# Products of constants, and the mark that begins them, left out where TensorE would stand

## The edit

All three calls of `keep_warm` are taken out, with the function; and with them the copy to `ranked_mark` on VectorE, its semaphore and TensorE's wait for it.

```diff
-        ranked_mark = sb("ranked_mark", [128, 1])
...
-        shift_ready, ranked = sem("shift_ready"), sem("ranked")
+        shift_ready = sem("shift_ready")
...
-            def keep_warm(count):
-
-                for _ in range(count):
-                    nc.tensor.matmul(PS[:, 7, :], ones[:, :], x[:, 0, 0:N], start=True, stop=True)
-
...
                         last = section_turn(bank, s)
-                        if args == (0, 0):
-                            last.then_inc(filled, 1)
-                            keep_warm(2)
-                            return
...
                 elif kind == "slotT":
-                    pe.wait_ge(ranked, 1 + l)
-                    keep_warm(2)
                     pe.wait_ge(slots_ready, 1 + l)
...
             def mixture(l):
-                keep_warm(3)
                 turn_rows(l, 0)
...
                     chain(v.max(top, src))
-                    if r == rounds - 3:
-                        v.tensor_copy(ranked_mark[:, :], minus_half[:, :]).then_inc(ranked, 1)
```

## What the kernel has to compute

```python
def expert_choice_moe(h, router_w, wg, wu, wd):
    b, n, d = h.shape
    cap = CAPACITY_FACTOR * n // N_EXPERTS
    aff = jax.nn.softmax((h @ router_w).astype(jnp.float32), axis=-1)
    gate, idx = lax.top_k(aff.swapaxes(1, 2), cap)
    xs = jax.vmap(lambda hb, ib: hb[ib])(h, idx)
    a = jnp.einsum('becd,edf->becf', xs, wg)
    u = jnp.einsum('becd,edf->becf', xs, wu)
    y = jnp.einsum('becf,efd->becd', jax.nn.silu(a) * u, wd) * gate[..., None].astype(h.dtype)
    return jax.vmap(lambda yb, ib: jnp.zeros((n, d), h.dtype).at[ib.reshape(-1)].add(yb.reshape(-1, d)))(y, idx)

...
    for l in range(DEPTH):
        m = jax.nn.silu(c) @ ada_w[l] + ada_b[l]
...
        x = x + g1 * y
        h2 = modulate(rms_norm(x, norm2_g[l]), sh2, sc2)
        x = x + g2 * expert_choice_moe(h2, router_w[l], exp_wg[l], exp_wu[l], exp_wd[l])
```

## The kernel as it stood

| what | before |
|---|---|
| median of 3 runs | 1512.83 us (1512.82 to 1514.57) |
| the profiled execution, its own time | 1512.35 us |
| its span | 1510.5 us |
| mean granted clock of TensorE | 0.981 |
| TensorE busy (matmul) | 1390.6 us, 92% |
| VectorE busy | 479.8 us, 32% |
| read from HBM, mean over the span | 492.99 MB, 331 GB/s |

### Profiler output for the unedited kernel

The page is one execution under the profiler, slowest core; times in us unless marked ns, Lnnn a source line. Parts: engine busy times, 40 slices in busy tenths (PEclk is TensorE's granted clock), DMA queues, the critical chain, the costliest instruction groups (busy, mean ns, idle before and its releaser), DMA issues.

```text
span 1510.5 us, 14488 instructions
## 1 busy us (share of the span) xinstructions
PE 1390.6 (92%) x5729; PEld 577.3 (38%) x5729; DVE 479.8 (32%) x924; ACT 224.8 (15%) x460; POOL 70.9 (5%) x155
## 2 busy tenths in 40 slices
PE   5999999979999989889989999997999998898996
PEld 3555555544333333233324444453433332332332
DVE  2436677351122122112113565634121221121113
ACT  3244331111001001000003121221100010000001
POOL 1010000000000000000001200000000000000001
PEclk9999999989999999999999999998999999999999
DMA  9837801689999999999998115649999999999995
GB/s 347 342 112 255 316 1 61 246 307 354 423 426 427 426 428 426 428 426 426 421 407 316 50 62 181 251 174 352 383 430 424 428 424 428 426 428 427 423 422 210
DMA packets 75866, 500.19 MB, mean 331 GB/s; under 512 B 8424, under 2 KB 9471, under 8 KB 45342
## 3 DMA queue, kind: packets, MB, share of 16 engines
q1 hardware_dynamic: 70142, 485.64, 78.8%
q0 software_dynamic: 2304, 8.39, 1.4%
q10 hardware_dynamic: 3360, 5.29, 1.0%
HBM read 492.99 MB, written 6.31 MB: 331 GB/s over the span
## 4 chain that ended last, share of the span: by engine, by line
PE 61%; DMA 31%; DVE 5%; issue 1%; SPq 1%; ACT 1%; POOL 0%; POOLq 0%; DVEq 0%; ACTq 0%
PE PS L1181 26%; DMA ring<-in_exp_wd_dram 12%; PE PS L974 7%; DMA ring<-in_exp_wg_dram 4%; DMA arena<-in_exp_wg_dram 4%; DMA ring<-in_exp_wu_dram 4%; PE PS L1213 4%; DMA hT<-in_exp_wu_dram 4%; PE PS L819 4%; PE PS L1008 4%; PE PS L768 3%; PE PS L1052 2%; PE PS L902 2%; DMA ring<-in_ada_w_dram 2%; PE PS L1073 1%
## 5 line engine op out<-in xcount | busy, mean ns | idle before, releaser
L1181 PE MATMUL PS<-ring,arena 128*64 128x512 f32 x2144 | 564.4, 603 | 41.4 <-DMA ring<-in_exp_wd_dram 22.3
L1181 PEld LDWEIGHTS PS<-ring,arena 128*64 128x64 f32 x2144 | 179.2, 138 | 363.3 <-issue 337.5
L1181 PE MATMUL PS<-arena 128*64 128x512 f32 x464 | 208.0, 595 | 5.5 <-DMA hT<-in_exp_wg_dram 3.7
L1960 DVE TENSOR_TENSOR x<-x,PS 128x512 f32<-128x512 f32 x128 | 87.8, 687 | 352.2 <-PE PS L1213 352.2
L1213 PE MATMUL PS<-arena 128*128 128x512 f32 x256 | 138.8, 631 | 3.7 <-DVE arena L1993 3.2
L1181 PE MATMUL PS<-hT,arena 128*64 128x512 f32 x288 | 130.4, 602 | 8.0 <-DMA arena<-in_exp_wd_dram 6.9
L974 PE MATMUL PS<-ring,hT 128*128 128x512 f32 x256 | 114.3, 602 | 0.3 <-DVE hT L1790 0.3
L1993 DVE SCALAR_TENSOR_TENSOR arena<-PS,arena,g_row 128x512 f32<-128x512 f32 x32 | 22.6, 746 | 237.4 <-PE PS L1181 237.4
L1181 PEld LDWEIGHTS PS<-arena 128*64 128x64 f32 x464 | 61.1, 137 | 73.7 <-issue 73.7
L1497 ACT ACTIVATE arena<-PS 128x512 f32<-128x512 f32 x32 | 17.4, 594 | 480.8 <-PE PS L1181 480.8
L1181 PE MATMUL PS<-xn,arena 128*64 128x512 f32 x152 | 70.9, 609 | 2.5 <-DVE arena L1982 1.5
(11 more groups left out here) (202 smaller groups left out, 1173.5 us busy)
## 6 DMA issues: line engine op xcount, KB each, us to landing
ring<-in_exp_wg_dram SPq DMA_DIRECT2D x46, 2048.0 KB, 29.8
ring<-in_exp_wd_dram SPq DMA_DIRECT2D x46, 2048.0 KB, 26.8
ring<-in_exp_wu_dram SPq DMA_DIRECT2D x42, 2048.0 KB, 24.2
ring<-in_ada_w_dram SPq DMA_DIRECT2D x24, 2048.0 KB, 12.3
arena<-in_exp_wg_dram SPq DMA_DIRECT2D x10, 2048.0 KB, 20.0
hT<-in_exp_wu_dram SPq DMA_DIRECT2D x10, 2048.0 KB, 29.0
arena<-in_exp_wu_dram SPq DMA_DIRECT2D x6, 2048.0 KB, 30.6
ring<-in_conv_w_pw_dram SPq DMA_DIRECT2D x6, 2048.0 KB, 20.9
```

What stands on the lines that cost most here:

```text
L1181: last = nc.tensor.matmul(PS[64 * e:64 * e + 64, bank + half, :], lhs[:, k, 64 * e:64 * e + 64], w[e][:, half * N:(half + 1) * N], start=k ...
L1960: v.tensor_tensor(part, part, PS[:, 6 + i % 2, :], ALU.add).then_inc(scat_added, 1)
```

## A guess before measuring

The ranking on VectorE and the gather end TensorE's waits, so the cost is a lower clock afterwards: two layers, 2 x (1.2 + 0.5 - 0.1) = 3.2 us slower, giving 1516.0 us, range 1512.7 to 1519.5.

## Timing with the edit

The edit hardly moved the run time (+0.34%).

| what | before | after |
|---|---|---|
| median of 6 runs, taken together | 1513.41 us (1512.06 to 1515.69) | 1518.6 us (1516.15 to 1522.98) |
| ratio to before, 95% interval | | 1.0034 (1.0021 to 1.0048) |
| the profiled execution, its own time | 1512.35 us | 1518.65 us |
| its span | 1510.5 us | 1516.8 us |
| mean granted clock of TensorE | 0.981 | 0.969 |

The kernel became slower by 0.34%, about 5.2 us.

What follows compares the result with a forecast made beforehand.

Steps and rivals of the forecast that it cites:

- the products filled waits that others end: Routing to experts, layer 0: products fill 1.95 us of the ranking wait, 3.72 of the gather wait; removal frees no time there.
- the clock would fall and the experts begin at the lower level: TensorE, idle 7.5 us then some 4.5 us without the products, was to begin the expert products at a lower granted clock.
- the start of the experts would lose 1.2 us a layer, 1.7 at most: Expert products from 345.10 us in layer 0: an estimated 0.8 to 1.7 us lost, entered as 1.2 a layer.
- the small products and turns around the gather would lose about 0.5 us a layer: Small products and turns around the gather, on the path: 0.2 to 0.8 us more lost, entered as 0.5 a layer.
- the mark's copy would give 0.1 us a layer: The mark's copy on VectorE, about 0.1 us a layer, was all that would leave the path.
- the delay would pass on to the end, and not be taken up by queued loads: Loads wait for buffers the expert products free, so delay passes on; if queued loads absorb it instead, 1512.6 us.
- the products at the start were worth nothing: At the kernel's start, the 2 removed products precede work that ends in a wait for a weight load: worth nothing.

## Afterwards

### Why the prediction was right, and where its sum was short

The main cause of the slower time is TensorE's clock at the start of the experts. Without the products of constants TensorE was idle about 7 us in the ranking and over 4 us during the gather, the granted clock stood at 0.50 (1.2 GHz) when the experts began, and the first 128 expert instructions took 30.53 and 29.80 us instead of 27.70 in each layer: 4.93 us in all. The spans of these two profiles differ by 6.3 us, the medians of the measured times by 5.2. The kernel with the same products shrunk to one column, mark and waits untouched, lost the same way (1521.37 us beside 1513.19, its first 128 instructions 29.67 and 30.66 us). With the wide products and the mark put back in both layers it was back at 1513.98 us, with 27.70 in both.

Point by point:

- That the products filled waits that others end, so that taking them out frees nothing: right. Before, the ranking and the gather ended TensorE's two waits; after, they still do, and the waits are longer by about what the products had filled.
- That the clock would fall and the experts begin at the lower level: right, in both layers. The Trainium skill, in "TensorE: Matmul & The Clock Gate" (Part 1: The HAM clock gate), says that "the default state is throttled, and activity releases the throttle". The traces here agree, in the kernel after: 0.50 from the idle ranking on, and 1.00 only after the experts had kept TensorE busy from 345.05 to about 351 us.
- That the start of the experts would lose 1.2 us a layer, 1.7 at most: too small. It lost 2.83 and 2.10 us, and over both layers of the three kernels whose experts began slow (this one, the one with one-column products, the one with products in the ranking alone), 1.89 to 2.96. The estimate was taken from the start of the convolution products, where the clock was 0.57 over one 4-us stretch; here it had been at 0.50 long before the experts began, and stayed there for nearly 6 us of dense products in layer 0. This term was the one mis-sized.
- That the small products and turns around the gather would lose about 0.5 us a layer: from the turned ranks to the experts it was 10.27 - 9.41 = 0.86 us and 10.60 - 9.88 = 0.72 us, a little more. The turns of the gathered rows took 1.95 us instead of 1.16; they begin when the rows are in, and all that follows waits for them.
- That the mark's copy would give 0.1 us a layer: not seen. From the turned affinities to the turned ranks it was 335.69 - 322.21 = 13.48 us before and 334.78 - 321.26 = 13.52 us after.
- That the delay would pass on to the end, and not be taken up by queued loads: right. The 2.78 us by which the second piece of expert work was late were still there at the first wait for a load, 120 us on. Up to there TensorE's products and the copies between them were the chain, with one wait of 0.2 us for a load. The loads were late as well: the first behind the experts' start was issued 2.78 us later, and they ran dry for a while (82 GB/s from 349 to 351 us, where it had been 432). From 390 to 500 us the kernels read 428 GB/s before and 427 after, so the loads did not catch up either.
- That the products at the start were worth nothing: nothing was measured. With only those out the ratio was 0.9998, though its interval, 0.9977 to 1.002, could hide 3 us. Where they stood the clock was 1.00 with them and without, from 16 to 98 us in the kernels before and after, and the work behind them ends in a wait for a weight load in both kernels (0.91 us before, 0.32 after). What came near 100 us is told in the last section.

The direction and the mechanism held; 3.2 us were forecast and 5.2 measured, mostly from the experts' start. That the loss would show was no firm forecast: the chances were 0.48 for slower by over 0.2% and 0.49 for within 0.2%, and the range of 6.8 us had room for both.

The two places in a layer work together. With only those ahead of the mixtures the experts ran at full speed, but the clock stayed at 0.50 through most of these products, where with both places it was back at 1.00 within 2 to 3 us of their start; so they took 5.48 instead of 3.72 us, and held up the turns of the gathered rows: 1515.01 us, which the interval of its ratio (0.9997 to 1.0034) doesn't tell from no loss. With only those in the ranking the clock fell again during the gather, and the time was 1520.62 us.

### What to carry to other kernels

Products that nobody reads can be worth their place if they stand in a wait that something else ends, right ahead of dense work on TensorE: read the granted clock in the stretch where the dense work begins, not its mean over the span (0.981 and 0.969 here). Here the filling had to be wide: the same products one column wide left the clock at 0.50 where the experts began. And it has to end before the awaited data arrive: at the low clock it took 5.48 instead of 3.72 us, and became a wait itself. The loss of 2 or 3 us at the head of a long stretch was not made up later here, where its products are the chain and free the buffers that the loads wait for.

### What the runs showed that was not expected

The clock also fell after stretches in which TensorE was busy with narrow products. The 16 router products of the last token tile (16 columns each) took 3.56 us before and 1.93 us after in layer 0, with nothing changed in them. The timeline before:

```profile
316.95 3.56 PE L946 MATMUL PS<-router,hT 128*128 128x16 f32 x16 [1.27 <-DVE hT L1784]
```

The timeline after:

```profile
317.62 1.93 PE L936 MATMUL PS<-router,hT 128*128 128x16 f32 x16 [1.26 <-DVE hT L1769]
```

Before, the granted clock was 0.50 from 317 to 321 us; after, it was 0.88 there and 0.50 from 321 to 324. In the six profiles these products took 1.93 us once and 3.56 or 3.57 us five times in layer 0, and 1.93 us twice in layer 1, in no relation to what was changed. So a difference of 1.6 us in one profile at such a place is no effect of a change.

A second such place lies near 100 us in layer 0: 16 products of one column each, from about 95 us, then wide ones. TensorE is busy without a break there, and yet in the kernel after the clock falls right behind the narrow products (stretches, columns as above; the last line is the kernel before):

```profile
95.00:98.00 3.00, 3.00 (x15) 3.00 (x13) 0.67 (x6) 1.16 (x2) 0.24 (x2) 1.00 1.02 379
98.00:101.00 3.00, 3.00 (x6) 1.69 (x7) 0.17 (x1) 0.38 (x1) 0.00 (x0) 0.53 1.00 361
...
98.00:101.00 3.00, 3.00 (x10) 2.12 (x11) 0.17 (x1) 0.58 (x1) 0.00 (x0) 1.00 1.05 395
```

From the end of the 16 products in the chain of waits to the first query projection (line 1032, 1020 after) it took 108.40 - 98.67 = 9.73 us after and 107.62 - 99.41 = 8.21 us before, 1.52 us more. The clock fell here in all four kernels that lack the 2 products at the start, at a cost of 1.52 to 3.07 us on the chain, and in neither of the two that have them, wide or one column wide. Whether leaving them out brings this about is not shown: the clock was 1.00 for about 70 us between, there is one profile of each kernel, and the router products fall on either level with no change to them. If it does, these products are worth something, and the interval with only them out has room for it.

In the two profiles compared above, this loss was covered up: the router products took 1.6 us less after, and the kernel after was 0.76 us ahead at 40 us. So the turned ranks began at 334.78 us after and at 335.69 before.
